# Loads of x on two queues, the first weight chunk behind them, and the first chunk's products in two halves

### What is the reference?

```python
h = rms_norm(x, norm_mix_g)          # x * rsqrt(mean(x*x) + 1e-5) * g
p = h @ w_in                         # 1024 x 5632, float32
u, q, k, v, g, ga, gb = split(p)     # u: 512 columns, S5 mixer
s5 = s5_mixer(u, lam, log_dt, B, C)  # diagonal state space: exp, cos, sin of lam*dt
q, k = rotary(q, pos), rotary(k, pos)
ret = retention(q, k, v)
# then the gated merge, w_out, the residual, and top-4 of 32 experts
```

### What does the change do?

x tiles 0 and 2 are issued by SyncE, 1 and 3 by ScalarE, which first loads the identity matrix alone. SyncE issues chunk 0 right behind its x tiles, without a wait, then the remaining constants, the positions and the S5 matrices ahead of chunk 1, and the router's weights after chunk 2. The scale-and-add ahead of the reciprocal root moves from GpSimd to VectorE. The low part of chunk 0 is formed in two halves, the second after two of the eight `h_lo` pieces. The products of chunk 0 run in a new order: both products with `h_hi` for pieces 0 to 3, then for 4 to 7, and then all products with `h_lo`.

```diff
         def _(sp):
-            sp.dma_start(cst_s[:, :], cst).then_inc(cst_in, 16)
+            xt = x.rearrange("(i p) d -> i p d", i=NT)
+            for i in (0, 2):
+                sp.dma_start(xn[:, i, :], xt[i]).then_inc(x_in[i], 16)
...
             for n in range(N_TRUNK):
-                if n == 0:
-                    sp.wait_ge(x_in[1], 16)
                 if n == 1:
-                    sp.wait_ge(x_in[NT - 1], 16)
+                    sp.dma_start(cst_s[:, P:N_CST], cst[:, P:N_CST]).then_inc(cst_in, 16)
+                    sp.dma_start(pos_i, pos.partition_broadcast(P)).then_inc(pos_in, 16)
+                    sp.dma_start(ring[:, 4, 512:1536], s5bc).then_inc(s5_in, 16)
...
                 sp.dma_start(ring[:, t_slot(n), :], wt[n]).then_inc(landed[t_slot(n)], 16)
                 if n == 2:
+                    sp.dma_start(rw_s[:, :, :], rw).then_inc(rw_in, 16)
                     sp.dma_start(decay, dmask).then_inc(dec_in, 16)
...
             for i in range(NT):
-                pool.wait_ge(squares, i + 1)
-                row_rstd(i).then_inc(rstd_ready, 1)
+                pool.wait_ge(mean_ready, i + 1)
+                TT(rs[:, i:i + 1], rs[:, i:i + 1], mhalf[:, 0:1], ALU.pow).then_inc(rstd_ready, 1)
...
-            pool.wait_ge(par_in, 32)
+            pool.wait_ge(par_in, 16)
+            pool.wait_ge(s5_in, 16)
...
-            for i in range(NT):
+            act.dma_start(cst_s[:, 0:P], cst[:, 0:P]).then_inc(ident_in, 16)
+            for i in (1, 3):
                 act.dma_start(xn[:, i, :], xt[i]).then_inc(x_in[i], 16)
             act.dma_start(par_s[:, :], par).then_inc(par_in, 16)
-            act.dma_start(ring[:, 4, 512:1536], s5bc).then_inc(par_in, 16)
-            act.dma_start(pos_i, pos.partition_broadcast(P)).then_inc(pos_in, 16)
-            act.dma_start(rw_s[:, :, :], rw).then_inc(rw_in, 16)
...
-            for i in range(NT):
-                dve.wait_ge(rstd_ready, i + 1)
-                TS(xn[:, i, :], xn[:, i, :], rs[:, i:i + 1], None, ALU.mult).then_inc(xn_ready, 1)
+            for i in range(NT + 1):
+                if i < NT:
+                    dve.wait_ge(squares, i + 1)
+                    TS(rs[:, i:i + 1], ss[:, i:i + 1], 1.0 / D, EPS, ALU.mult, ALU.add).then_inc(mean_ready, 1)
+                if i:
+                    dve.wait_ge(rstd_ready, i)
+                    TS(xn[:, i - 1, :], xn[:, i - 1, :], rs[:, i - 1:i], None, ALU.mult).then_inc(xn_ready, 1)
...
-            split_chunk_t(0)
+            def split_half(h):
+                v = slice(h * CH // 2, (h + 1) * CH // 2)
+                return TT(w_lo[t_slot(0)][:, v], ring[:, t_slot(0), v], t_high(0)[:, v].bitcast(F32), ALU.subtract)
+
+            dve.wait_ge(t_rounded, 1)
+            split_half(0).then_inc(half_split, 1)
             for k in range(KD):
+                if k == 2:
+                    split_half(1).then_inc(t_split, 1)
                 dve.wait_ge(h_rounded, k + 1)
...
-            channel_major("u", C_U, hT, KD, lambda k: emptied(f"xT{k}"))
+            def first_chunk():
+                w_h, w_l = (w.rearrange("p (k n) -> p k n", k=KD) for w in (t_high(0), w_lo[t_slot(0)]))
+                b = [bk("u0"), bk("u1")]
+                pe.wait_ge(t_rounded, 1)
+                pe.wait_ge(half_split, 1)
+                for q in range(2):
+                    if q:
+                        pe.wait_ge(t_split, 1)
+                    for m in range(2):
+                        if q == 0:
+                            pe.wait_ge(*emptied(f"xT{m}"))
+                        for k in range(KQ * q, KQ * q + KQ):
+                            if m == 0:
+                                pe.wait_ge(h_rounded, k + 1)
+                            for w in (w_h, w_l):
+                                MM(b[m][:, :], w[:, k, m * P:(m + 1) * P], h_hi[:, k, :],
+                                   start=(k == 0 and w is w_h), stop=False)
+                for m in range(2):
+                    for k in range(KD):
+                        if m == 0:
+                            pe.wait_ge(*emptied(f"xT{k}"))
+                        last = MM(b[m][:, :], w_h[:, k, m * P:(m + 1) * P], h_lo[:, k, :], start=False, stop=(k == KD - 1))
+                    last.then_inc(bank_full, 1)
+
+            first_chunk()
+            channel_major("u", C_U, hT, KD, None, range(2, 4))
```

More of the change, by code:

```diff
@@ L355, in build @@
         par_in, cst_in, pos_in, dec_in = sem("par_in"), sem("cst_in"), sem("pos_in"), sem("dec_in")
+        ident_in, s5_in = sem("ident_in"), sem("s5_in")
+        mean_ready, half_split = sem("mean_ready"), sem("half_split")
         moe_in, gf_in, gfin_in = sem("moe_in"), sem("gf_in"), sem("gfin_in")
@@ L804, in _ @@
             round_chunk_t(0)
-            act.wait_ge(par_in, 32)
+            act.wait_ge(par_in, 16)
             act.wait_ge(squares, NT)
@@ L1566, in _ @@
             hT = (h_hi, h_lo)
-            pe.wait_ge(cst_in, 16)
+            pe.wait_ge(ident_in, 16)
             b = [start(f"xT{k}") for k in range(KD)]
```

### What did one profiled run look like?

The page is one execution under the profiler, slowest core; times in us unless marked ns, Lnnn a source line. Parts: engine busy times, 40 slices in busy tenths (PEclk is TensorE's granted clock), DMA queues, the critical chain, the costliest instruction groups (busy, mean ns, idle before and its releaser), DMA issues.

```text
span 1645.4 us, 23201 instructions
## 1 busy us (share of the span) xinstructions
PE 1605.0 (98%) x7833; PEld 1336.0 (81%) x7833; DVE 1286.0 (78%) x1035; ACT 1029.7 (63%) x835; POOL 487.7 (30%) x393
## 2 busy tenths in 40 slices
PE   6999999999979999999999999999999999999997
PEld 5899888878857888888888888888888888888885
DVE  5644541265578899999899999899999899999986
ACT  4232232253337777777777777777777777777774
POOL 3969993000011322222222222232222232222220
PEclk9999999999989999999999999999999999999999
DMA  5231122235359999999999999999999999999992
GB/s 224 79 107 52 52 103 77 77 128 205 115 202 411 367 368 373 374 368 362 376 367 370 366 372 371 369 371 372 368 368 367 369 374 372 365 375 362 385 324 103
DMA packets 76612, 473.46 MB, mean 288 GB/s; under 512 B 14187, under 2 KB 14323, under 8 KB 23008
## 3 DMA queue, kind: packets, MB, share of 16 engines
q1 hardware_dynamic: 64544, 450.27, 71.5%
q0 software_dynamic: 9104, 16.87, 4.2%
q10 hardware_dynamic: 2928, 5.83, 1.0%
HBM read 465.72 MB, written 22.74 MB: 297 GB/s over the span
## 4 chain that ended last, share of the span: by engine, by line
PE 91%; DVE 4%; DMA 3%; issue 1%; POOL 1%; ACT 1%; POOLq 0%; DVEq 0%; ACTq 0%
PE bank L1803 20%; PE bank L1804 20%; PE bank L1807 20%; PE bank L1542 16%; PE bank L1562 3%; PE bank L1753 2%; DMA big<-h_rows,get 2%; PE bank L1785 2%; PE bank L1795 2%; PE bank L1791 2%; PE bank L1644 1%; DVE w_lo L1092 1%; PE bank L1633 1%; DMA ring<-wt 1%; PE bank L1742 0%
## 5 line engine op out<-in xcount | busy, mean ns | idle before, releaser
L1338 DVE TENSOR_TENSOR w_lo<-ring,w_hi 128x2048 fp32r<-128x2048 f32 x380 | 864.2, 2288 | 67.2 <-ACT w_hi L967 61.5
L967 ACT ACTIVATE w_hi<-ring 128x2048 fp32r<-128x2048 f32 x379 | 727.5, 1920 | 261.6 <-PE bank L1807 261.5
L1803 PE MATMUL bank<-w_hi,x_hi 128*128 128x512 f32 x1024 | 399.8, 390 | 0.3 <-DVE x_lo L1351 0.3
L1804 PE MATMUL bank<-w_hi,x_lo 128*128 128x512 f32 x1024 | 399.7, 390 | 0.0
L1807 PE MATMUL bank<-w_lo,x_hi 128*128 128x512 f32 x1024 | 274.2, 390 | 0.0
L1804 PEld LDWEIGHTS bank<-w_hi,x_lo 128*128 128x128 f32 x1024 | 192.3, 188 | 40.9
L1807 PEld LDWEIGHTS bank<-w_lo,x_hi 128*128 128x128 f32 x1024 | 192.3, 188 | 40.2
L1803 PEld LDWEIGHTS bank<-w_hi,x_hi 128*128 128x128 f32 x1024 | 192.5, 188 | 39.1 <-DVE x_lo L1351 0.8
L740 POOL DMA_INDIRECT sums<-big,put x31 | 49.7, 1604 | 564.2 <-ACT big L1008 564.2
L1803 PE MATMUL bank<-w_hi,a_hi 128*128 128x512 f32 x512 | 202.5, 395 | 0.0
L1804 PE MATMUL bank<-w_hi,a_lo 128*128 128x512 f32 x512 | 199.7, 390 | 0.0
(11 more groups left out here) (317 smaller groups left out, 2053.6 us busy)
## 6 DMA issues: line engine op xcount, KB each, us to landing
ring<-we SPq DMA_DIRECT2D x384, 1024.0 KB, 7.0
ring<-wt SPq DMA_DIRECT2D x33, 1024.0 KB, 4.9
big<-x ACTq DMA_DIRECT2D x8, 512.0 KB, 7.3
sums<-big SPq DMA_DIRECT2D x4, 512.0 KB, 2.8
h_rows<-big SPq DMA_DIRECT2D x4, 512.0 KB, 2.8
big<-dmask SPq DMA_DIRECT2D x1, 1024.0 KB, 13.1
big<-sums SPq DMA_DIRECT2D x2, 512.0 KB, 3.9
ring<-sums SPq DMA_DIRECT2D x2, 512.0 KB, 5.9
```

The source lines that it names most:

```text
L967: act.activation(w_hi[hi_slot(s)], ring[:, ring_slot(FIRST + c), :], ACT.Copy).then_inc(w_rounded, 1)
L1338: TT(w_lo[slot], ring[:, slot, :], w_hi[hi_slot(s)].bitcast(F32), ALU.subtract).then_inc(w_split, 1)
L1803: MM(dst, hi[:, k0 + k, :], w_h[:, k, :], start=(first and k == 0), stop=False)
L1804: MM(dst, lo[:, k0 + k, :], w_h[:, k, :], start=False, stop=False)
```

### What were the times without the change?

| | |
|---|---|
| time, median of 3 runs (lowest to highest) | 1648.22 us (1648.14 to 1648.82) |
| profiled execution: own time / span | 1647.2 us / 1645.4 us |
| TensorE matmul busy | 1605.0 us (98%) |
| VectorE busy | 1286.0 us (78%) |
| ScalarE busy | 1029.7 us (63%) |
| GpSimd busy | 487.7 us (30%) |
| HBM read / written | 465.72 MB / 22.74 MB |

### Did it help?

The kernel needs nearly the same time, 0.21% less.

| | before | after |
|---|---|---|
| time, median of 20 runs each (lowest to highest) | 1648.88 us (1646.54 to 1651.56) | 1644.74 us (1641.82 to 1649.05) |
| ratio, with 95% interval | | 0.9979 (0.9973 to 0.9985) |
| profiled execution: own time / span | 1647.2 / 1645.4 us | 1646.47 / 1644.6 us |
| TensorE matmul busy | 1605.0 us | 1604.7 us |
| transposes of x end | 15.63 us | 18.22 us |

The kernel is faster by 0.21% (0.15 to 0.27%), which is 3.5 us (2.5 to 4.5) of 1648.88; the two medians lie 4.1 us apart, and what follows goes by the ratio. The direction was forecast; the gain was to be 5.8 us.

A forecast was written before the change was run, and what follows sets the result against it. TensorE was taken to bound the kernel, fed by a chain in the opening. Products start 5.8 us earlier, within the S5 cap of 4.5 + 1.4 = 5.9 us: 1648.2 - 5.8 = 1642.4 us, range 1640.2 to 1645.2.

The forecast's parts named there:

- The chunk would land near 11 us instead of 15.5: Opening loads: without the wait for x, 3.27 MB stand ahead of the first weight chunk's end; it is rounded 4.5 us earlier.
- The x tiles come as before, so squares, scaling and transposes (until about 13) keep up: Opening, x path: x arrives unchanged, so its processing, transposes ending at about 13 us, does not delay the earlier chunk.
- Products would start at 14.8 instead of 20.59 us: TensorE's first products wait only for half a split (1.15 us) and one low part, so start 5.8 us earlier.
- The low clock may go: First products: the gap after the transposes shrinks, so the granted clock of 0.51 may go, worth up to 1.9 us.
- The gain is capped by GpSimd's S5 chain, plus a slack of 1.4 us: GpSimd's chain, ending at 81.7 us, moves only 4.5; TensorE needs it at 83.11, so the gain is held at 5.9 us.
- Everything behind shifts whole: After the S5 chain: all later work hangs on TensorE and keeps the opening's whole gain.

### Why was the prediction right in direction and too high in size?

The kernel became 3.5 us faster (ratio 0.9979, 0.9973 to 0.9985); 5.8 us was forecast. The cause of the gain is the new loads: with them alone the kernel took 0.9975 (0.9966 to 0.9985) of its time before, with the new compute parts alone 0.9997 (0.9988 to 1.0007). Of the 5.8 us that the first products were to gain they gained 1.6, because TensorE's transposes of x, which the forecast had end at about 13 us, ended at 18.22. They had ended at 15.63 already in the kernel before. The rest is the change's own doing: the first weight chunk, now issued without a wait, takes DMA time from the x tiles on the other queue, and VectorE's new order passes this delay on to the transposes.

- **The chunk would land near 11 us instead of 15.5.** Held. It was issued at 1.7 us, landed 9.4 us later, at 11.1, and was no longer waited for when ScalarE had finished its squares at 12.99.
- **"The x tiles come as before, so squares, scaling and transposes (until about 13) keep up."** This is the step that failed, in both halves.
  - The end of the transposes was misread. Before the change the last scaling ended at 13.7 us, but the transposes ran from 9.40 to 15.63; the first product, at 20.59, was preceded by 4.96 us without work on TensorE. So even with x as before, the high parts of h could not follow the chunk's rounding at 13.0, and the sum put this wait of some 2.6 us at nothing. With the loads of before and the new compute parts the transposes ended at 15.13, with the new loads and the compute parts of before at 15.63.
  - The x tiles did not come as before. Bytes were summed as if x came first, but x and the chunk stood on two queues, and the chunk was served beside tiles 1 and 3. Between 7.3 and 11.1 us each queue sent about 204 packets, which was 0.98 MB for the chunk's queue (some 0.79 of it the chunk) and 0.56 MB for the other. Tile 1 landed at 9.4 us and tile 3 at 11.9, against 6.9 and 9.5 before. With the chunk and all behind it held until x was there they landed at 7.7 and 8.9. With all of x on the chunk's own queue, ahead of it, tile 3 landed at 8.7, the transposes ended at 13.55, and the high parts of h started at 13.10, against 17.26 with the change and 17.36 before.
- **A wait that the forecast left out of the sum.** VectorE prepares tile i+1 ahead of scaling tile i, so scaling 0 waits for tile 1, and the late tile 1 moved the first transpose to 11.57 us. With this order alone put back, it came at 8.11, the transposes ended at 17.06, and TensorE reached the block behind the S5 chain 1.44 us earlier (some 0.2 to 0.5 us of it may be tiles that landed earlier in that execution).
- **Products would start at 14.8 instead of 20.59 us.** They started at 19.00. With all x tiles on SyncE's queue, ahead of the chunk, they started at 15.37.
- **The low clock may go.** It went: from 20 to 25 us the granted clock was 1.00 instead of 0.51, with 24 matmuls instead of 11.
- **The gain is capped by GpSimd's S5 chain, plus a slack of 1.4 us.** The mechanism held, and its size followed from the late h: the chain's end moved by 0.8 us instead of 4.5, TensorE waited 0.70 us for it, and the block behind it started at 80.93 instead of 83.11, which is 0.8 + 1.4 = 2.2 us earlier instead of 5.9. With all x tiles on SyncE's queue the chain's end moved by 4.0 us, the lead was 4.0 + 1.4 = 5.4 us and the wait 1.70; with the chain started earlier besides, the lead was 6.5 us and the wait 0.72.
- **Everything behind shifts whole.** Not in each execution. In the profiled one a lead of 2.43 us at 465 us was 1.68 us behind the routing and 0.84 near the end. Part of this was TensorE's clock: its first product of the expert loop, at 487.33 us, took 0.75 us at the low clock, where the one of before, at 489.61, took 0.51. With all x tiles on SyncE's queue the lead fell from 5.51 us at 492 us to 3.91 at 499, while the products took 0.43 us apiece instead of 0.23 and the granted clock was 0.78 and then 0.88 instead of 1.00.

What stays open: the measured 3.5 us (2.5 to 4.5) is more than the 2.2 us that the one trace shows behind the S5 chain, and the kernel with all x tiles on SyncE's queue, 3.2 us ahead there, measured 0.9973 (0.9964 to 0.9983), which cannot be told from 0.9979. The mean granted clock varied between the runs of the changed kernel, and their times with it: 12 of the 20 had 0.993 or 0.994 and took 1644.2 us on average, 7 had 0.990 or 0.991 and took 1647.8. In the profiled execution of before, with a mean of 0.992, 6.9 us at half clock in the opening (18.0 to 24.9) make up 0.002 of the span, 3.4 us; this is an estimate, and no trace shows where the clock was low in the 7 slower runs of the changed kernel. Nor is it shown why the 32 transposes took 6.65 us in the changed kernel, 6.23 in the one before and 5.21 with all x tiles on SyncE's queue, with a granted clock of 1.00 each time. The loss of another 0.8 us between 514 and 1614 us is not explained.

### What carries over to other kernels?

A large load whose wait is taken off shares the DMA engines with whatever it used to wait for. If something else is needed first, put it on the same queue, ahead, rather than on a second queue beside it: here that made h 4.2 us earlier, with the chunk landing at 11.3 us instead of 11.1, though the time of the whole kernel, 0.9973 against 0.9979, could not be told apart. An order that interleaves item i+1 ahead of item i is only free while item i+1 arrives in time; check it against the arrivals that the change itself will cause. And when a wait is taken out of a sum, read the end of every other input from its own row: the transposes' end, 15.63, was in the trace before the change.

### What did the runs show of the hardware?

- Two queues with work sent nearly equal numbers of packets, not of bytes: 203 and 205 packets but 0.98 and 0.56 MB in 3.8 us. In the kernel with the new loads alone it was 205 and 204 packets, 1.00 and 0.56 MB. The Trainium skill, "Trainium Kernel Development and Optimization", section "Key Constraints", states that DMAs from the several issuing engines run on the same 16 DMA engines and interleave; the trace agrees, with a total of 406 GB/s in that stretch, as against 399 to 422 in the kernel before from 5.6 to 10.1 us.
- Idle stretches of TensorE of nearly the same length had different effects on its clock. With all x tiles on SyncE's queue it was idle from 13.55 to 15.37, 1.8 us, and the granted clock stayed at 1.00. With the chunk held back it was idle from 15.87 to 17.92, 2.05 us, and the clock was 0.50 (1.2 GHz) from about 18 to 21.5; with the new loads alone, idle from 15.63 to 17.72, it was 0.50 from about 18 to 21. In the kernel before, idle from 15.63 to 20.59, it fell at about 18, within the gap. With the loads of before and the new products it was idle from 15.13 to 19.46 and the clock fell only in the 20 to 21 us slice (0.56), while it was already busy, and was back at 1.00 by 24.
- GpSimd operations of 0.22 us on 128x16 took 1.84 to 2.38 us when they ran beside VectorE's 2.28 us split of a chunk. In the changed kernel this cost the S5 chain some 0.2 us: VectorE's next step in it started 2.40 us after the start of the split, against 2.20 in the kernel before, where no GpSimd operation ran beside it.
